# Grouping the tail's input loads of a hybrid attention and RWKV layer into three parts, with one semaphore for both halves of a weight block

## What was changed

SyncE's loads at the tail's start are grouped: units 0, 1 to 3, and 4 to 7 each get one transfer for `x_cols`, one for `low_out` and, for units below 5, one for `high_out`. The low weight halves of units 4 and 5 are issued after the second group, those of units 6 and 7 after the third, and then the three high halves. Low and high half of a unit count on one semaphore, which TensorE waits for as a whole before its first product with that unit's weights. GpSimd waits by group. VectorE adds the third column group of units 0 to 5 in one loop ahead of the first two column groups, waiting for the group's `x_cols` in place of GpSimd's sum, which covers other columns.

```diff
--- before.py
+++ after.py
@@ -2462,7 +2462,7 @@
     S1d = u_sum[1][:, 3 * NW:3 * NW + 10 * P].rearrange("p (k n) -> p k n", k=10), u_sum[2][:, FH * P:12 * P].rearrange("p (k n) -> p k n", k=1)
     Alo, Ahi = (w[:, 0:FB * P].rearrange("p (k n) -> p k n", k=FB) for w in wA)
 
-    names = """xr_in0 xr_in1 xr_in2 xr_in3 xr_in4 xr_in5 xr_in6 xr_in7 g_in hi_in5 hi_in6 hi_in7 in0 in1 in2 in3 lo_read u_hi1 zero ps_done end_done part_ok h_ok hc_ok sq_ok acc_ok ssq_ps ms_ok r_ok rb_ps rb_ok u_lo u_hi h_st
+    names = """x_in0 x_in1 x_in2 o_in0 o_in1 o_in2 g_in in0 in1 in2 in3 lo_read u_hi1 zero ps_done end_done part_ok h_ok hc_ok sq_ok acc_ok ssq_ps ms_ok r_ok rb_ps rb_ok u_lo u_hi h_st
         t1_ok t2_ok t3_ok t4_ok w_in0 w_in1 s1_ok s2_ok s3_ok s4_ok p1_ps p6_ps p7_ps p5_ps x_ps z_ps w_ps
         p1_ok y_done u3_ok c22_ok x_done z_done w_done th11 th22 th21 th12 c_ok hid_ok
         a11_in a12_in a21_in a22_in e1_ok e2_ok e3_ok e4_ok f1_ok f2_ok f3_ok f4_ok q1_ps q6_ps q7_ps q5_ps q4_ps q2_ps q3_ps
@@ -2471,31 +2471,23 @@
     block = phase.block()
 
     UNITS = 2 * FH
+    X_PARTS = ((0, 1), (1, 4), (4, KD))
     DOWN = [(nh, j) for nh in range(2) for j in range(KH)]
 
     @block.sync
     def _(sp):
-        def residual_in(u):
-            sp.dma_start(low_out[:, u], io.y[u][:, 0:OC]).then_inc(s[f"xr_in{u}"], 16)
-            sp.dma_start(hT[:, u], io.x_cols[u]).then_inc(s[f"xr_in{u}"], 16)
-            if u < HIGH:
-                sp.dma_start(high_out[:, u], io.y[u][:, OC:2 * OC]).then_inc(s[f"xr_in{u}"], 16)
-
-        def low_weights(u):
+        for i, (a, b) in enumerate(X_PARTS):
+            sp.dma_start(hT[:, a:b], io.x_cols[a:b].rearrange("k p n -> p k n")).then_inc(s[f"x_in{i}"], 16)
+            sp.dma_start(low_out[:, a:b], io.y[a:b, :, 0:OC].rearrange("k p n -> p k n")).then_inc(s[f"o_in{i}"], 16)
+            if a < HIGH:
+                sp.dma_start(high_out[:, a:min(b, HIGH)], io.y[a:min(b, HIGH), :, OC:2 * OC].rearrange("k p n -> p k n")).then_inc(s[f"o_in{i}"], 16)
+            if i == 1:
+                for u in (4, 5):
+                    sp.dma_start(wa[u], io.w_out[u][:, 0:4, :]).then_inc(s[f"in{u - 4}"], 16)
+        for u in (6, 7):
             sp.dma_start(wa[u], io.w_out[u][:, 0:4, :]).then_inc(s[f"in{u - 4}"], 16)
-
-        def high_weights(u):
-            sp.dma_start(wr[u], io.w_out[u][:, 4:, :]).then_inc(s[f"hi_in{u}"], 16)
-
-        low_weights(4)
-        low_weights(5)
-        for u in range(5):
-            residual_in(u)
-        for u in (5, 6, 7):
-            high_weights(u)
-            residual_in(u)
-            if u < 7:
-                low_weights(u + 1)
+        for u in sorted(wr):
+            sp.dma_start(wr[u], io.w_out[u][:, 4:, :]).then_inc(s[f"in{u - 4}"], 16)
         sp.dma_start(g_ffn[:, :], io.g_ffn).then_inc(s["g_in"], 16)
 
         def load_unit(u):
@@ -2569,7 +2561,7 @@
 
         def weights_here(u):
             if u >= 4:
-                pe.wait_ge(s[f"in{u - 4}"], 16)
+                pe.wait_ge(s[f"in{u - 4}"], 32 if u in wr else 16)
 
         for u in range(KD - 2):
             weights_here(u)
@@ -2581,8 +2573,6 @@
                     pe.wait_ge(s["h_ok"], 2 * u - 1 + n)
                 whole = n == 0 or u < HIGH
                 last = out_product(6 + n, wa[u], 0, OUT_COLS[n], True, whole)
-                if not whole and n == 1:
-                    pe.wait_ge(s[f"hi_in{u}"], 16)
                 if not whole and u < KD - 1:
                     last = out_product(6 + n, wr[u], 4, OUT_COLS[n], False, True)
                 if whole or u < KD - 1:
@@ -2778,12 +2768,14 @@
     @block.gpsimd
     def _(pool):
         tt = pool.tensor_tensor
-        for u in range(KD):
-            pool.wait_ge(s[f"xr_in{u}"], 48 if u < HIGH else 32)
-            last = tt(hT[:, u, 0:OC], hT[:, u, 0:OC], low_out[:, u], ALU.add)
-            if u < HIGH:
-                last = tt(hT[:, u, OC:2 * OC], hT[:, u, OC:2 * OC], high_out[:, u], ALU.add)
-            last.then_inc(s["part_ok"], 1)
+        for i, (a, b) in enumerate(X_PARTS):
+            pool.wait_ge(s[f"x_in{i}"], 16)
+            pool.wait_ge(s[f"o_in{i}"], 32 if a < HIGH else 16)
+            for u in range(a, b):
+                last = tt(hT[:, u, 0:OC], hT[:, u, 0:OC], low_out[:, u], ALU.add)
+                if u < HIGH:
+                    last = tt(hT[:, u, OC:2 * OC], hT[:, u, OC:2 * OC], high_out[:, u], ALU.add)
+                last.then_inc(s["part_ok"], 1)
         for u in range(UNITS):
             if u == 2:
                 pool.wait_ge(s["ms_ok"], 2)
@@ -2830,8 +2822,12 @@
         dve.memset(ones, 1.0).then_inc(s["zero"], 1)
         dve.memset(row_ms[:, :], 1.0).then_inc(s["zero"], 1)
         dve.wait_ge(s["zero"], 3)
+        def part_in(u):
+            for i, (a, _) in enumerate(X_PARTS):
+                if u == a:
+                    dve.wait_ge(s[f"x_in{i}"], 16)
+
         def residual_end(u):
-            dve.wait_ge(s["part_ok"], u + 1)
             dve.wait_ge(s["end_done"], u + 1)
             c = OUT_COLS[2]
             tt(hT[:, u, c], pb[LAST_BANK[u]][:, 0:TOK - 2 * OC], hT[:, u, c], ALU.add).then_inc(s["hc_ok"], 1)
@@ -2849,11 +2845,12 @@
         def weighted(k, c, ok):
             dve.tensor_scalar(uT[:, k, c], hT[:, k, c], g_ffn[:, k:k + 1], None, ALU.mult).then_inc(s[ok], 1)
 
+        for u in range(KD - 2):
+            part_in(u)
+            residual_end(u)
         for u in range(KD - 1):
             residual(u, 0)
             residual(u, 1)
-            if u < KD - 2:
-                residual_end(u)
             if 0 < u < KD - 1:
                 add_squares(u - 1)
         residual(KD - 1, 0)
```

## What the kernel has to compute

```python
D_MODEL, SEQ, DEC_SEQ, D_FF = 1024, 1024, 32, 2816

def layer_tail(x, attn, rw, attn_out_g, w_out, norm_ffn_g, w_gate, w_up, w_down):
    mix = jnp.concatenate([rmsnorm(attn, attn_out_g), rw], axis=-1)
    h = x + mix @ w_out
    u = rmsnorm(h, norm_ffn_g)
    return h + (jax.nn.silu(u @ w_gate) * (u @ w_up)) @ w_down
```

## Where the time went without the edit

| | before |
|---|---|
| time, median of 3 runs | 1805.66 us (1803.3 to 1805.9) |
| time of the profiled execution | 1805.66 us, span 1803.9 us |
| mean granted clock of TensorE | 0.992 |
| TensorE matmul busy | 1728.3 us (96%) |
| VectorE / ScalarE / GpSimd busy | 951.5 / 414.0 / 617.5 us |
| read from / written to HBM | 136.40 / 23.04 MB |

### One profiled run, no edit

How to read it: one execution, slowest core, us unless ns; L and a number is a source line. 1 busy time by engine, 2 the same in 40 slices (tenths; PEclk the granted TensorE clock), 3 DMA queues, 4 the chain that set the end, 5 groups by cost and what they waited for, 6 DMA issues and landing times.

```text
span 1803.9 us, 34817 instructions
## 1 busy us (share of the span) xinstructions
PE 1728.3 (96%) x14732; PEld 1309.8 (73%) x14732; DVE 951.5 (53%) x1758; ACT 414.0 (23%) x945; POOL 617.5 (34%) x431
## 2 busy tenths in 40 slices
PE   5899999999998996999999999999999999999998
PEld 4566666666665654666666888888888888888887
DVE  2757767767766675666435433444433345526322
ACT  2343333333334232556211001011110010000000
POOL 2654663663653552000150211222212221635332
PEclk9999999999999998999999999999999999999999
DMA  9443253243244312610052111011110112333431
GB/s 351 161 159 109 62 163 109 78 146 109 79 134 112 106 40 73 184 49 13 18 223 96 47 47 47 25 47 47 48 47 24 47 47 76 121 104 105 145 104 53
DMA packets 89008, 169.36 MB, mean 94 GB/s; under 512 B 29627, under 2 KB 62987, under 8 KB 84630
## 3 DMA queue, kind: packets, MB, share of 16 engines
q1 hardware_dynamic: 79510, 117.85, 20.5%
q10 hardware_dynamic: 9344, 49.29, 7.9%
HBM read 136.40 MB, written 23.04 MB: 88 GB/s over the span
## 4 chain that ended last, share of the span: by engine, by line
PE 49%; DVE 1%; issue 0%; POOL 0%; ACT 0%; DVEq 0%
PE psum L2613 45%; PE psum L2566 4%; DVE u_sum L2876 0%; DVE mixT L2877 0%; PE psum L2601 0%; POOL row_ms L2790 0%; DVE mixT L2850 0%; DVE hid L2847 0%; DVE rb L2896 0%; PE psum L2607 0%; DVE hid L2837 0%; DVE yout L2997 0%; DVE part L2946 0%; DVE part L2996 0%; DVE part L2912 0%
## 5 line engine op out<-in xcount | busy, mean ns | idle before, releaser
L2613 PE MATMUL psum<-mixT,wA 128*128 128x264 f32 x1408 | 335.2, 386 | 0.4 <-DVE mixT L2877 0.4
L2613 PEld LDWEIGHTS psum<-mixT,wA 128*128 128x128 f32 x1408 | 267.4, 190 | 46.4 <-issue 0.8
L2613 PE MATMUL psum<-u_sum,wA 128*128 128x264 f32 x1232 | 297.2, 386 | 2.3 <-DVE part L2912 1.5
L497 PE MATMUL psum<-wsl,xt 128*128 128x368 f32 (+2 forms) x1100 | 286.4, 451 | 8.8 <-DMA wsl<-in_w_in 5.5
L2613 PEld LDWEIGHTS psum<-u_sum,wA 128*128 128x128 f32 x1232 | 233.8, 190 | 43.0 <-issue 3.2
L497 PEld LDWEIGHTS psum<-wsl,xt 128*128 128x128 f32 (+1 forms) x1100 | 151.8, 172 | 91.9 <-issue 18.1
L2795 POOL TENSOR_TENSOR wA<-wA 128x512 f32<-128x512 f32 x22 | 29.4, 1337 | 392.4 <-DMA wA<-in_w_gate 197.1
L2613 PE MATMUL psum<-hid,wA 128*128 128x264 f32 x528 | 120.2, 386 | 2.1 <-DVE hid L2948 1.5
L2613 PEld LDWEIGHTS psum<-hid,wA 128*128 128x128 f32 x528 | 100.2, 190 | 19.9 <-issue 2.8
L2201 PE MATMUL psum<-kT,qT 104*128 104x346 f32 (+7 forms) x224 | 80.1, 477 | 12.5 <-DMA kT<-scratch_kT 9.1
L1539 POOL TENSOR_TENSOR Ls<-Lraw,con 128x512 f32<-128x512 f32 x45 | 48.8, 1093 | 97.1 <-ACT Lraw L1143 66.1
(11 more groups left out here) (363 smaller groups left out, 2904.0 us busy)
## 6 DMA issues: line engine op xcount, KB each, us to landing
wsl<-in_w_in ACTq DMA_DIRECT2D x27, 1472.0 KB, 6.5
wA<-in_w_down SPq DMA_DIRECT2D x32, 704.0 KB, 4.2
wA<-in_w_gate SPq DMA_DIRECT2D x22, 512.0 KB, 4.3
wA<-in_w_up SPq DMA_DIRECT2D x22, 512.0 KB, 4.3
mixed<-proj SPq DMA_DIRECT2D x8, 784.0 KB
xt<-in_x_tiles SPq DMA_DIRECT2D x9, 512.0 KB, 5.1
wsl<-in_w_in SPq DMA_DIRECT2D x3, 1472.0 KB, 13.4
hid<-in_x_cols SPq DMA_DIRECT2D x8, 528.0 KB, 7.2
```

Of the source, the lines that this page charges most:

```text
L497: return pe.matmul(out, lhsT, rhs, start=start, stop=stop)
L2613: ins = pe.matmul(pb[bank][:, 0:NW], left(k), right(k), start=first and k == 0, stop=k == depth - 1, skip_group_check=not first)
```

## Timing with the edit

The kernel now needs 1.0% more time.

| | before | after |
|---|---|---|
| median | 1805.73 us | 1822.95 us (1821.68 to 1823.5) |
| ratio, 95% interval | | 1.0101 (1.009 to 1.0113) |
| profiled execution, span | 1803.9 us | 1821.6 us |
| mean granted clock of TensorE | 0.992 | 0.984 |

The change makes the kernel 1% slower, about 17 us by the medians, 17.7 us by the spans. All of that comes out of the tail's first stage. Over 24 further executions of the kernel after, which run from 1820.5 to 1826.7 us, the median is 1823.4 us.

The account below looks back on a forecast made before the run. The prediction took TensorE's output-projection matmuls to bound the tail's first stage. It summed 1805.7 + 15.2 (late restart) - 1.5 (queue filling sooner) + 0.8 (clock) = 1820.2 us, range 1816.0 to 1823.0.

Parts of the forecast that it names:

- The stage is bound by TensorE: Tail's first stage: output-projection matmuls run unbroken for 68.67 us, so their delay reaches the end at full length.
- When the high half lands: SyncE's load queue: unit 5's high half, after 8,000 KB in all, lands at about 922.9 us; TensorE continues 15.2 us late.
- TensorE waits twice: Before the products of units 4 and 5: two gaps, the first hidden in the total of 15.2 us.
- 1.5 us off: Start of the load queue: fewer, larger transfers may fill it sooner, so 1.5 us was subtracted.
- 0.8 us for the clock: TensorE after an idle stretch: granted clock 0.66 for 5 us, up to 1.7 us lost; 0.8 us was added.
- The sum: Whole kernel: 1805.7 + 15.2 (late restart of TensorE) - 1.5 + 0.8 = 1820.2 us.
- VectorE's additions moved ahead: VectorE's end additions ahead of the first residual: they wait for the same product, then 0.45 us each fits beside TensorE.
- The way to "not slower": Load queue: side-by-side transfers land the 256 KB high half by 908, giving 1806 us; chances 0.01 faster, 0.03 within 0.2%.

## Review

### Why the prediction got its direction and cause right and two of its terms wrong

The main cause is the wait that the change puts before the third-column product of unit 5. TensorE now waits there for both halves of the weight block on one semaphore, though this product reads only the low half, and the high half stands behind 7,744 KB of other loads. TensorE restarts 14.95 us later than it did, and then works for some microseconds at the 1.2 GHz level of its clock, which costs another 3.06 us. Together the stage is 18.01 us longer, and the time went from 1805.73 to 1822.95 us (ratio 1.0101, 1.009 to 1.0113). With the two halves counted separately again and nothing else undone the kernel took 1813.83 us, and its stage was 7.90 us longer than before instead of 18.01. Those 7.90 us are a wait of 6.11 us for the low weight half of unit 4, which the change moved behind 3,648 KB of other loads, and the clock after it.

Point by point:

- **The stage is bound by TensorE, so a delay goes to the end in full.** Right. The matmuls formed an unbroken chain of 68.67 us; it became 86.68 us, and what follows it took 837.4 us before and 837.3 us after.
- **When the high half lands.** The prediction counted the bytes queued up to each load and placed them between GpSimd's adds in the kernel before, which wait for loads of the same queue. The byte count was right. It gave 922.9 us for the 8,000 KB up to the high half of unit 5 and 912.3 us for the 3,904 KB up to the low half of unit 4; TensorE restarted at 922.47 and 911.81 us. Counting from the stage's start, which was 0.22 us earlier, these are misses of 0.2 and 0.3 us.
- **TensorE waits twice, ahead of unit 4's and of unit 5's product, and only the end of the second counts.** Right. The gaps were 6.16 and 7.07 us. With the low halves loaded first the first gap vanished, the other became 14.77 us, and the kernel took 1823.95 us, no less.
- **1.5 us off, as larger transfers would fill the queue sooner.** This step failed. It had no row behind it. The restart came 0.2 us earlier than the byte count gave, so the credit was worth 0.2 us and made the sum 1.3 us too small.
- **0.8 us for the clock.** This step failed too, and more. The prediction had a row from another part of the kernel with a granted clock of 0.66 over 5 us, so up to 1.7 us of loss, and took half of it. It took the loss from one short idle stretch for the upper bound. Measured: 3.06 us. Unit 5's product took 4.21 us instead of 2.02, and the 64 instructions behind it 21.71 instead of 20.80, with a granted clock of 0.50 from 920 to 925 us and 0.67 from 925 to 930. With the same gaps filled by useless matmuls the granted clock stayed at 1.00, TensorE resumed just as late, and the stage was 3.04 us shorter. So the clock, and not the transfers in flight, made those products slow. The Trainium skill's page "TensorE: Matmul & The Clock Gate", section "What's actually happening", has idle as the state of 1.2 GHz and sustained activity as what releases 2.4 GHz; the trace agrees, with 0.50 granted after the waits and 1.00 where the gaps were filled.
- **The sum.** 15.2 - 1.5 + 0.8 = 14.5 us was forecast, 14.95 + 3.06 = 18.01 us is what the stage shows. Of the 3.5 us between them 2.26 are the clock and 1.25 the moment of the restart, from which the credit for larger transfers had been taken off. The range ended at 1823.0 us. The median of 1822.95 us lies just inside it, but the ratio of 1.0101 puts the time at 1805.66 x 1.0101 = 1823.9 us, above it.
- **VectorE's additions moved ahead.** The prediction said that they fit in beside TensorE. Within the change that held, as TensorE's waits for weights ended later than the additions needed, though the fifth one had itself waited for `x_cols` until 917.79 us. It does not hold without those waits. With both waits on weights undone, the kernel still took 1814.25 us: VectorE waited in its fifth end addition for `x_cols` of units 4 to 7, left a PSUM bank full, and TensorE stood 4.66 us and then lost 3.05 us to the clock. That cost of 7.7 us lay hidden under the larger one. With VectorE's order put back too, the time was 1805.96 us, ratio 0.9999 (0.999 to 1.0009). How much VectorE's new order would cost without the grouped `x_cols` transfer that it waits for, no run shows.
- **The way to "not slower": transfers side by side, so that the small high half overtakes.** It did not happen. The Trainium skill, "DMA: Bandwidth & Descriptors", section "Queues, rings and completion order", says that completion is not first in, first out for each issuing engine. Here the loads that TensorE, VectorE and GpSimd waited for became visible in the order of their issue, at the places that the bytes ahead of them gave. The load could not have overtaken by landing at 908 anyway: its issue began at 912.28 us, where the prediction had 905.

The grouping of the loads itself, which is most of the diff, is by itself worth nothing either way: ratio 0.9999 with it alone. The joint wait alone, put into the kernel before, cost 11 us (1816.76 us), as there only 5,328 KB stand in the queue up to the high half, and the wait was 7.91 us.

### What to carry to other kernels

When transfers share one saturated queue, a wait costs the bytes ahead of its last transfer, so give each consumer a semaphore for just what it reads, and read landing times off other consumers' waits in the trace; here this was good to 0.3 us. Add TensorE's slow restart to a gap that stops it for several microseconds: 1.6 to 3.2 us for gaps of 4.7 to 14.8 us in these runs. When several waits overlap only the last shows, and undoing it uncovers the next: here the 18.0 us by which the stage had grown became 7.9 with the joint wait undone, 7.7 with the order of the low halves undone too, and 0 with VectorE's order put back as well.

### What the runs showed of the hardware that was not expected

- The loss to the clock did not grow with the idle time. After a gap of 14.8 us it was 1.58 us, after 7.9 us it was 3.16, after 6.1 us 1.79, after 4.7 us 3.05. The Trainium skill's page "TensorE: Matmul & The Clock Gate", section "What's actually happening", calls the slow start variable from run to run; with one profile of each kernel, these numbers neither confirm that nor exclude a dependence on the code. The executions of one kernel differ by as much: 1822.55 to 1825.45 us with the low halves first, where the profile with the loss of 1.58 us is that of the shortest execution.
- The clock also moved while TensorE did little. Its mean was 0.54 from 910 to 915 us, where TensorE worked for 3.19 us on the 8 instructions of unit 4; it was 0.81 from 915 to 920, where it worked for 0.40 us, and 0.50 from 920 to 925.
- After the change the engine that issues the transfers is held up for longer. Before, SyncE's issues in this stage took 0.42 to 0.91 us each, and 1.60 us for the last `x_cols`. After the change the timeline shows 2.37 us for one of 768 KB and 4.02 us for two of 256 KB. These two are as small as before, so the size of the issued transfer alone does not set it. That the larger transfers queued ahead do is likely, but not shown:

```profile
904.35 2.37 SPq L2481 DMA_DIRECT2D hid<-out_y  x1
...
908.23 4.02 SPq L2488 DMA_DIRECT2D hid<-in_w_out  x2
912.28 2.89 SPq L2490 DMA_DIRECT2D hid<-in_w_out  x3
```

  The high half of unit 5 was issued at 912.28 us, 7 us later than I had counted, and landed where the bytes alone had put it: the queue was full all the while.
